# Second block rebuilt: gated convolution first, input normed ahead of the xb units, tokens stationary

## What was changed

The gated product (glu) now runs before the xb units, and C and z between the first of them. All single-pass units hold the tokens stationary (`row_unit`), with the columns of the weights spread over the column groups, so that no partial sums are left to add; transposes take the place of the folds. The input is normed before the xb products (`T2`), and the 4-tap convolution reads PSUM directly. The tap products, decays, turns and half of the state products stand between the xb units. The gated output is worked in two halves. The own weight units have a new plan of buffers: 16 of them are asked for by the end of the feed-forward, where it was 8, and 26 more stand in the load queue ahead of the tenth xb unit. The diff is cut; each "..." leaves lines out.

```diff
-O_C, O_GLU, O_Z, O_OUT, O_WQ, O_SK, O_WQ2, NO = 0, 4, 20, 28, 44, 52, 54, 62
...
+O_GLU, O_C, O_Z, O_OUT, O_WQ, O_SK, O_WQ2, NO = 0, 16, 20, 28, 44, 52, 54, 62
...
+        LANDS = [("l_glu0", O_GLU, 8), ("l_glu1", O_GLU + 8, 8), ("l_c", O_C, 4), ("l_z", O_Z, 8),
+                 ("l_o0", O_OUT, 6), ("l_o1", O_OUT + 6, 8), ("l_o2", O_OUT + 14, 2), ("l_q0", O_WQ, 8), ("l_sk", O_SK, 2), ("l_q1", O_WQ2, 8)]
...
-            e.wait_ge(s["meta_h"], 1)
-            e.wait_ge(s["meta_l"], 1)
-            first_pair(U_XB, [ps[xb_bank(n)][:, 0:SEQ] for n in range(2)], 3, XH, XL)
-            for m in range(2, 12):
-                if m >= 6:
-                    e.wait_ge(s["xb"], m - 5)
-                h_unit(U_XB + m, ps[xb_bank(m)][:, 0:SEQ], C272)
-                if m == 2:
-                    tile_sum(4, SQ2, 4, 1, SEQ)
...
+            def row_unit(bank, x, w, first, last):
+
+                m = x.shape[1]
+                n = w.shape[1] * m // 128
+                for g in range(128 // m):
+                    t = e.matmul(ps[bank][m * g:m * g + m, 0:n], x, w[:, n * g:n * g + n], start=first, stop=last,
+                                 skip_group_check=True)
...
+            for u in range(O_C):
+                c = u % 8
+                if u == 0:
+                    e.wait_ge(s["pads"], 1)
+                if u in (0, 4):
+                    e.wait_ge(s["xg"], u // 4 + 1)
+                if c == 0:
+                    e.wait_ge(*landing(u))
+                row_unit(2 + u // 8, XG[:, c, :], ring(u), c == 0, c == 7).then_inc(s["own"], 1)
+                if u == 4:
+                    tile_sum(6, SQ2, 4, 1, LEFT + SEQ)
+                if u == 10:
...
+            def c_units():
+                e.wait_ge(s["sg"], 1)
+                e.wait_ge(*landing(O_C))
+                for n in range(4):
+                    for r in range(2):
+                        t = row_unit(2, XG[:, 2 * n + r, :], ring(O_C + n)[:, 512 * r:512 * r + 512], n + r == 0, n + r == 4)
+                    t.then_inc(s["own"], 1)
...
+            def z_units():
+                for c in range(8):
+                    if c == 0:
+                        e.wait_ge(*landing(O_Z))
+                    row_unit(3, XG[:, c, HALO:WIN], ring(O_Z + c), c == 0, c == 7).then_inc(s["own"], 1)
...
-            def tiled_unit(u, banks, x, c, n):
-
-                weights_own(own_number(u))
-                m = x.shape[1]
-                places = 128 // m
-                for half_ in range(2):
-                    at = m * ((c + half_ * places // 2) % places)
-                    t = e.matmul(ps[banks[half_]][at:at + m, :], x, ring(own_number(u))[:, 512 * half_:512 * half_ + 512],
-                                 start=c < places, stop=c >= n - places, skip_group_check=True)
-                t.then_inc(s["unit"], 1)
...
-            def fold(n, banks, src, sum_parts):
-
-                e.wait_ge(s["fo_a"], n + 1)
-                e.wait_ge(s["fo_v"], n + 1)
-                for m in range(8):
-                    out = ps[banks[m // 4]][:, WIDE * (m % 4):WIDE * (m % 4) + WIDE]
-                    t = e.matmul(out if src is GFOLD else wide(out), src[:, 128 * m:128 * m + 128], sum_parts,
-                                 start=True, stop=True)
...
+            def out_units(c0, c1):
+
+                for c in range(c0, c1):
+                    if c in (0, 6, 14):
+                        e.wait_ge(*landing(O_OUT + c))
+                    row_unit(7, CV[:, c, :] if c < 8 else YC[:, c - 8, :], ring(O_OUT + c), c == 0, c == 15).then_inc(s["own"], 1)
...
+            for n in range(12):
+                out = ps[xb_bank(n)][:, 0:SEQ]
+                if n >= 4:
+                    e.wait_ge(s["xc"], 6 * ((n - 4) // 2) + 6)
+                if n == 0:
+                    first_unit(U_XB, out, 3, lambda k: XH[:, k, :], lambda k: XL[:, k, :], s["nh"], s["nl"])
+                else:
+                    h_unit(U_XB + n, out, C272)
+                if n == 0:
+                    gate_turns()
+                    c_units()
+                if n == 1:
+                    c_turns()
+                    z_units()
+                if n == 2:
+                    z_turns()
+                    step_products()
+                if n == 3:
+                    step_sizes()
+                if n == 5:
+                    decay_sums()
+                if n == 6:
+                    decays(0)
+                    decays(1)
+                if n == 7:
+                    decays(2)
+                    c_times_b()
+                if n == 8:
+                    turn_inputs(0)
+                if n == 9:
+                    turn_inputs(1)
+                    e.wait_ge(s["lw"], 3)
+                    stat_sum(1, 7, 384, LNR[:, 1, :])
+                if n == 10:
+                    stat_sum(3, 7, 448, LNR[:, 0, :])
+                    mixed_states(0)
+                    mixed_states(1)
+            e.wait_ge(s["ln_s"], 1)
+            out_units(0, 4)
+            turn_inputs(2)
+            out_units(4, 8)
+            group_sums(0)
+            mixed_states(2)
+            turn_inputs(3)
+            e.wait_ge(s["yc"], 4)
+            out_units(8, 12)
+            mixed_states(3)
+            group_sums(1)
+            keep_warm(4, WARM_OUT, 256)
+            e.wait_ge(s["yc"], 8)
+            out_units(12, 16)
+
+            def row_turns(n, bank, src):
+
+                e.wait_ge(s["ro_a"], n + 1)
...
+            def query_units(b, bank):
 
                 for c in range(8):
-                    tiled_unit(U_GLU + 8 * half_ + c, (2, 3), XG[:, c, 0:GLU_ROWS], c, 8)
-
-            step_sizes()
-            e.wait_ge(s["window"], 2)
-            e.wait_ge(s["rs"], N_IN2)
-            for n in range(4):
-                own_unit(O_C + n, ps[4][:, WIDE * n:WIDE * n + WIDE], XG)
-            e.wait_ge(s["xb"], 12)
-            glu(0)
-            decay_sums()
-            e.wait_ge(s["pads"], 8)
-            fold(0, (0, 1), GFOLD, FOLDW[:, :])
-            glu(1)
-            e.wait_ge(s["cx"], 1)
-            z(0)
-            e.wait_ge(s["rr"], 2)
-            decays(0)
-            decays(1)
-            e.wait_ge(s["ga"], 4)
-            fold(1, (0, 1), GFOLD, FOLDW[:, :])
-            z(1)
-            z(2)
-            z(3)
-            decays(2)
-            for hf in range(2):
-                turn_inputs(0, hf)
-            c_times_b()
-            for k in range(1, 3):
...
-            raw_high(XH[:, :, N_META:SEQ], "mixw", 8)
+            for c in range(0, 8, 2):
+                e.wait_ge(s["xa"], 8 + c + 2)
+                e.activation(SQ2[:, c:c + 2, :], XP[:, c:c + 2, :], ACT.Square).then_inc(s["sq"], 1)
...
+            for c in range(8):
+                e.wait_ge(s["nt"], 8 + c + 1)
+                e.activation(XH[:, c, :], T2[:, c, :], ACT.Copy).then_inc(s["nh"], 1)
+            e.wait_ge(s["own"], O_GLU + 8)
+            e.wait_ge(s["gt"], 1)
+            e.activation(SGM, ps[2][:, :], ACT.Sigmoid, scale=RWZ[:, 0:1]).then_inc(s["sg"], 1)
...
-            for _ in raw_low(24, XH[:, :, N_META:SEQ], XL[:, :, N_META:SEQ], "mixw"):
-                pass
+                if c % 4 == 3:
+                    at = slice(c - 3, c + 1)
+                    e.wait_ge(s["xa"], 8 + c + 1)
+                    e.tensor_tensor(XG[:, at, 0:WIN], XP[:, at, bass.ds(first_own, WIN)], cols(V("mixw", c - 3, 4), WIN),
+                                    ALU.mult).then_inc(s["xg"], 1)
...
+            sum_tiles(3, SQ2, SQ_IN2, LEFT + SEQ)
+            e.tensor_copy(XSEL, XP[:, :, bass.ds(first_own, WIN)]).then_inc(s["xg"], 1)
+            e.wait_ge(s["rs"], N_IN2)
+            RIX = RSI[:, 544:544 + LEFT + SEQ]
+            e.reciprocal(RIX, RSI[:, 0:LEFT + SEQ]).then_inc(s["ri"], 1)
+            e.wait_ge(s["ri"], N_IN2)
+            own_row = RIX[0:1, bass.ds(first_own, WIN)]
+            e.wait_ge(s["riw"], 1)
+            e.tensor_copy(RIW[0:1, :, 0:WIN], rows(own_row, 2)).then_inc(s["riw"], 1)
+            e.tensor_copy(RIZ[0:1, :, :], rows(RIX[0:1, bass.ds(first_own + HALO, OWN)], 4)).then_inc(s["riw"], 1)
+            for c in range(11):
+                if c < 8:
+                    e.scalar_tensor_tensor(T2[:, c, :], XS[:, c, :], V("mixw", c), RIX[:, LEFT:LEFT + SEQ],
+                                           ALU.mult, ALU.mult).then_inc(s["nt"], 1)
+                if c >= 4 and c % 2 == 0:
+                    e.wait_ge(s["nh"], 24 + c - 2)
+                    e.tensor_tensor(XL[:, c - 4:c - 2, :], T2[:, c - 4:c - 2, :], XH[:, c - 4:c - 2, :],
+                                    ALU.subtract).then_inc(s["nl"], 1)
...
-                e.tensor_tensor(XB[:, m, 3:3 + SEQ], ps[xb_bank(m)][:, 0:SEQ], RIP[:, LEFT:LEFT + SEQ],
-                                ALU.mult).then_inc(s["xb"], 1)
...
+                        e.scalar_tensor_tensor(XO[:, i, k:SEQ], ps[xb_bank(n)][:, 0:SEQ - k], V("scw", 4 * i + 3 - k),
```

(120 more changed lines are left out.)

823 lines of the change are left out of this document (359 added, 464 removed).

## The program it belongs to

```python
h = jnp.concatenate([meta, x], axis=1)                 # 16 meta tokens + 256 tokens
u = rmsnorm_2(h, norm_mix_w)
proj = u @ w_in                                        # z 1024 | xbc 2048 | dt 16 | conf 2 x 1024
z, xbc, dt_raw, conf_in = jnp.split(proj, ...)
# ssd_mixer
xbc = silu(causal_depthwise_conv(xbc, conv_w, conv_b)) # 4 taps
y = ssd_chunked(...)                                   # decays exp(segsum(dt * a)); (C B) * decay * dt, times x
y = (y + D * x) * silu(z); y = grouped_rmsnorm(y) * norm_w
# conformer_conv
h2 = causal_depthwise_conv(a * sigmoid(g), conv_w, conv_b)  # 31 taps
y_conf = silu(layernorm(h2))
h = h + concat([y_ssd, y_conf]) @ w_out
h = h + peer_ffn(rmsnorm_2(h, norm_ffn_w), ...)        # query product, two scores, top 16 of 256,
                                                       # gathers of 4 KB rows of w_down and w_up
return rmsnorm_2(h, norm_final_w)[:, N_META:]
```

## Where the time went without the edit

| | us |
|---|---|
| median of 3 runs (lowest, highest) | 609.48 (609.33, 610.03) |
| the profiled execution, its own time | 610.85 |
| span of its slowest core (cores 599.0 to 609.0) | 609.0 |
| PE / DVE / ACT / POOL busy in the span | 520.5 / 346.0 / 256.8 / 109.3 |
| chain that ended last: PE / DVE / issue / DMA | 62% / 13% / 11% / 6% |
| granted TensorE clock, mean of the slowest core | 0.874 |
| moved by DMA | 125.90 MB, mean 207 GB/s |

### Its profile

One profiled execution on the slowest core, in us unless ns is written; L12 is line 12 of the kernel. 1 busy time (PEld: TensorE's weight loads), 2 busy tenths in 40 slices (PEclk: granted clock), 3 DMA queues, 4 the chain that ended last, 5 costly groups with the idle time before them and its releaser, 6 DMA issues.

```text
span 609.0 us, 8306 instructions; the slowest of 8 cores (599.0 to 609.0 us)
## 1 busy us (share of the span) xinstructions
PE 520.5 (85%) x3251; PEld 399.6 (66%) x3251; DVE 346.0 (57%) x631; ACT 256.8 (42%) x431; POOL 109.3 (18%) x111
## 2 busy tenths in 40 slices
PE   6999999999999999999999998999999912445255
PEld 2999877666899999988888898966883311000000
DVE  3885665444876666744454697515942540884163
ACT  5658644445855565634343663425520202120003
POOL 0100000000000000000000123147500065568450
PEclk8998999799999999999999998998778855555557
DMA  8854322133169886575555454699649679999992
GB/s 274 263 180 138 125 81 70 36 129 114 54 186 268 274 287 212 153 225 178 199 178 193 144 168 150 211 328 343 225 139 309 217 211 312 311 304 326 325 336 91
DMA packets 35464, 125.90 MB, mean 207 GB/s; under 512 B 4226, under 2 KB 5122, under 8 KB 35298
## 3 DMA queue, kind: packets, MB, share of 16 engines
q1 hardware_dynamic: 25778, 91.14, 46.8%
q0 software_dynamic: 9216, 33.56, 17.2%
q10 hardware_dynamic: 432, 0.69, 0.3%
HBM read 125.24 MB, written 0.13 MB: 206 GB/s over the span
## 4 chain that ended last, share of the span: by engine, by line
PE 62%; DVE 13%; issue 11%; DMA 6%; another core or an unknown queue 3%; ACT 2%; POOL 1%; DVEq 0%; SPq 0%; ACTq 0%; POOLq 0%
PE ps L431 7%; PE ps L432 7%; PE ps L433 7%; PE ps L725 5%; PE ps L723 5%; PE ps L724 5%; PE ps L851 2%; PE ps L976 2%; DMA spare<-in_w_up,plain 2%; DVE W L1390 2%; PE ps L619 2%; PE ps L770 2%; DMA DEEP<-in_w_up,plain 2%; DVE plain L1659 1%
## 5 line engine op out<-in xcount | busy, mean ns | idle before, releaser
L1390 DVE TENSOR_TENSOR W<-raw,W 128x1024 fp32r<-128x1024 f32 x101 | 122.8, 1223 | 94.7 <-ACT W L1005 94.6
L1005 ACT ACTIVATE W<-raw 128x1024 fp32r<-128x1024 f32 x105 | 110.1, 1054 | 88.3 <-PE ps L725 50.2
L431 PE MATMUL ps<-XH,W 128*128 128x256 f32 (+1 forms) x360 | 104.3, 290 | 2.4 <-DVE W L1390 2.4
L432 PE MATMUL ps<-XL,W 128*128 128x256 f32 (+1 forms) x360 | 103.9, 289 | 0.0
L433 PE MATMUL ps<-XH,W 128*128 128x256 f32 (+1 forms) x360 | 103.2, 287 | 0.0
L431 PEld LDWEIGHTS ps<-XH,W 128*128 128x128 f32 x360 | 69.6, 193 | 3.6 <-issue 2.6
L433 PEld LDWEIGHTS ps<-XH,W 128*128 128x128 f32 x360 | 70.0, 194 | 0.0
L432 PEld LDWEIGHTS ps<-XL,W 128*128 128x128 f32 x360 | 69.6, 193 | 0.0
L1994 POOL MEMSET plain<- 128x36 f32 x1 | 0.1, 138 | 322.6 <-DVE X L1570 322.6
L976 PE MATMUL ps<-DEEP,plain 128*32 128x512 f32 x60 | 23.8, 1037 | 33.0 <-DVE plain L1927 15.9
L725 PE MATMUL ps<-W,F1L 128*128 128x512 f32 x128 | 50.6, 396 | 0.0
(11 more groups left out here) (332 smaller groups left out, 1039.8 us busy)
## 6 DMA issues: line engine op xcount, KB each, us to landing
raw<-in_w_ff SPq DMA_DIRECT2D x64, 512.0 KB, 4.5
DEEP<-in_w_own SPq DMA_DIRECT2D x32, 512.0 KB, 8.7
spare<-in_w_own SPq DMA_DIRECT2D x18, 512.0 KB, 11.2
raw<-in_w_in SPq DMA_DIRECT2D x17, 512.0 KB, 4.8
raw<-in_w_xb SPq DMA_DIRECT2D x12, 512.0 KB, 3.3
raw<-in_w_own SPq DMA_DIRECT2D x12, 512.0 KB, 5.0
raw<-in_w_out SPq DMA_DIRECT2D x8, 512.0 KB, 3.3
raw<-in_w_kv SPq DMA_DIRECT2D x4, 512.0 KB, 3.5
```

The costliest lines, as they stand in the source:

```text
L431: e.matmul(out, wh, xh, start=first, stop=False, skip_group_check=shared)
L432: e.matmul(out, wh, xl, start=False, stop=False, skip_group_check=shared)
L1005: e.activation(parts_at(u)[0], source(u), ACT.Copy).then_inc(s["hi"], 1)
L1390: e.tensor_tensor(low_, source(u), high_, ALU.subtract).then_inc(s["lo"], 1)
```

## Timing with the edit

The kernel now needs 1.2% less time.

The changed kernel took 602.18 us (median of 4 runs, 601.38 to 604.37); the kernel before, on the same chip, 609.75 us. The ratio is 0.9878, with a 95% interval of 0.9849 to 0.9908: 7.4 us faster (609.75 x 0.0122). The forecast was 582.5 us, so some 20 us of the forecast gain are missing.

What follows compares the result with a forecast made beforehand. The prediction took PE to bound the kernel from the feed-forward's end to the second block's new input. Net work 13 us, overlap 10 and queries 4 were taken off: 609.5 - 13 - 10 - 4 = 582.5 us, range 566 to 600.

Steps and rivals of the forecast that it cites:

- the earlier norm: Ahead of the xb products: norming the input first was to cost little, some 2 us.
- the overlap term: Among the xb units: tap products and layer norm overlapping them was to take away a further 10 us.
- the other way for the time to end: Late C and z weights and DVE queue stall PE 2.5 us per xb unit, clock 1.2 GHz: 613 us; slower 0.08.
- The series behind the last xb unit: After the last xb unit: taps through last output units run in series, some 12 us with PE hardly filled.
- late z weights and a crowded DVE: In the stretch up to the second input: weights landing late for z and a crowded DVE may cost 3 us.
- idle time before: In the old stretch: PE idle time and warming products that are removed, about 5 us set against the added series.
- C and z with the tokens stationary: C and z products: 27.2 us busy becomes 3.5 us for C and about 4 for z, saving about 19 us.
- Folds into transposes: Folds of 4.8 and 4.3 us become transposes of about 3 us, saving 6 us.
- The gated product fills the time of the norm: Before the xb units: sixteen glu units, 14 us and not shortened, fill the time of the input's squares, root and norm.
- The query part saves 4 us without folds: From the second input to the first gather, 20.0 us before: queries were to shorten by 4 us without folds.
- the gathers keep their 120 us: From the first gather on: the gather phase, about 120 us, was to keep its length.

## Afterwards

### Why the prediction was wrong

Said was 582.5 us from 609.5: 23 us off the stretch from the end of the feed-forward to the second block's new input, and 4 us off the query part. Measured were 7.4 us in all.

**The main cause.** The change took some 16 us of work off TensorE in that stretch, and new waits with a lower clock ate nearly all of it. In two traces from one chip the stretch took 122.3 us before and 121.4 us after, as medians of the cores. TensorE's idle time in it rose from 6.4 to 16.9 us, and its mean clock fell from 0.96 to 0.92 of full speed. Take off the idle time, and the clock's loss by a rough estimate (length times one less the clock, so 4.9 and 9.7 us), and there are left about 111 us of work before and 95 us after: 16 us gained, 15 lost again. The proof is the kernel with the waits closed (useless products in them, no table loads in ScalarE, earlier loads): 110.2 us with 11.6 us of added work, clock 1.00, 2.6 us idle, and the kernel 13 us faster than the changed one (ratios to the kernel before of 0.9678 and 0.9892). Less its idle time and its added work, that stretch holds 96 us, which bears out the 95. With the useless products alone in the changed kernel the ratio was 0.9758.

**Which step failed.** For the stretch the forecast added up 23 us of work saved (25 less 2 for the earlier norm), took off 10 us for waits (12 and 3 less 5) and put on 10 us for overlap. Measured, by the estimate above, were 16 us of work, 10.5 us more idle time and 5 us more lost to the clock. So of the 22 us that are missing, 10 are the overlap term, 7 are work that was over-sized, and 5 are the clock, which was not in the sum.

**Point by point.**

- *Overlap of tap products and layer norm with the xb units takes away a further 10 us.* This is the step that failed most. No row stood behind the term, and there was not as much idle time to take away: TensorE was idle for 5.7 and 6.4 us in the whole stretch before (medians of two traces), of which 5 were already counted as given back. Where TensorE is the bound, work on other engines costs no time to begin with; moved under the xb units it gained nothing that the traces show, and put its chains in TensorE's way. Without this term the forecast would have been 592.5 us.
- *The clock.* It was named in the other way for the time to end (stalls of 2.5 us at each xb unit from late weights and a long DVE queue, 613 us), and not in the sum. That way was right in kind, though most of the waits came from ScalarE and were fewer: on the slowest core the clock was 0.54 for the 7.3 us behind a wait of 2.5 us. The Trainium skill, page "TensorE: Matmul & The Clock Gate", section "Loop structure matters more than you think", says that the order of the work decides whether matmuls keep the full clock, and that a long wait for DMA between them loses it. The trace agrees in kind, with its 0.54, though the wait ahead of it was a short one and not for DMA.
- *The series behind the last xb unit costs 12 us, late z weights and a crowded DVE 3 us, and idle time before gives back 5 us.* The net, 10 us, is near the 10.5 us by which the idle time grew, but that is luck, as the waits are elsewhere. The 23 us behind the last xb unit have 4.5 us idle; between the xb units TensorE waits 2.5 us for the step sizes (two table loads in that chain), 3.2 us for a silu (one table load), 1.5 and 1.4 us for copies out of PSUM, and 0 to 5.3 us for z's weights; ahead of the first xb unit it waits 2.4 us for the sum of squares. With the table loads gone, the waits for the step sizes, for that silu and for the one ahead of the output units fell from 2.48, 3.15 and 2.94 us to 0.60, 1.73 and 1.52 us (one core of each kernel), and the time to 0.9752 of the kernel before.
- *C and z with the tokens stationary save 19 us.* Right mechanism, too large: 23.8 us became 7.3 us, and part of the 23.8 us was at a lower clock; at full clock on both sides it is 14.8 us, as an estimate. The 27.2 us that the forecast started from were read on a core whose clock was 0.85 in that stretch. The Trainium skill, page "TensorEngine Tiling (Array Packing)", section "Theoretical Speedup", allows up to 4 times where the small dimension is at most 32. The trace agrees: at C's rate (7.38 us for 64 products) z's eight units would have taken 14.8 us before, and they took 3.66 us after, 4.0 times less, though the two orders of work differ in more than the tiling.
- *Folds into transposes, 6 us.* Too large: the three folds in the stretch took 2.00, 1.92 and 2.00 us, and the four sets of turns in their place take about 1.8 us, so 4 us. The 9.1 us that it started from held a fourth fold, 2.39 us, which stands in the query part, so that one was counted twice.
- *The gated product fills the time of the norm, which costs 2 us more.* Nearly: from the end of the feed-forward to the first xb unit it is 23.6 us at full clock against 4.9 us; the gated product's 14.6 us are moved there, and 4 us are new, 3 of them idle.
- *The query part saves 4 us without folds, the gathers keep their 120 us.* Right in size: 20.0 and 19.4 us became 16.0 and 16.1, and from the first gather to the end every trace of every kernel had 118.6 to 120.9 us as the median of its cores. The mechanism was right in part only, so the size is partly luck. The one fold there took 2.0 us at full clock, and the turns in its place take 0.9 us. The rest is something else: on four cores the query part before ran at a clock of 0.81 and after at 1.00, and on those at full clock TensorE waited before for weights that had not landed, for 2.85 us in all on one core, where in the changed kernel they have landed (DMA's share there fell from 0.70 to 0.02 on the slowest cores). With ten useless products in the query part it took 20.4 us and the gathers began that much later.

Of the 7.4 us the query part is the surest share, 3.3 to 4 us. The stretch before it gives 0.9 to 1.7 us; the rest, 1.7 to 3.4 us, stands in the traces ahead of the end of the feed-forward and is open.

### What to carry to other kernels

When work moves under a busy engine, list each wait that the engine's own queue gets by the move, with the chain behind it (table loads, copies, small operations), before counting any gain from overlap: an engine that works in order paid here for each of them, and TensorE paid again with its clock. A gain from overlap cannot be larger than the idle time that the bounding engine has; here 15 us were counted on 6 us. Only what leaves the bounding engine counts, and its price is read at the clock of its row. A few products that nobody reads, put into the waits, tell in one run whether a stretch suffers from its clock: here they made the kernel faster by 1.1 to 1.3% with 11.6 us more work.

### What the runs showed of the hardware

- Behind waits of 2.48, 3.15 and 2.94 us the clock was 0.54 over the next 7.3 us, 0.69 over 5.5 us and 0.55 over 3.5 us, on one core in one execution. Behind a wait of 5.29 us it was 0.78 over the next 7.3 us, and full in the 15.4 us from 381.3 us on. So the longest wait did not cost the most.
- A lower clock also came with no wait: 0.81 for 7 us in which TensorE was busy throughout, on four of eight cores in one execution, and 1.00 in the same window on another core. What brings it on is open.
- To remove a wait can leave the time as it was: with no core waiting for z any more the stretch kept a clock of 0.88 and took 123.0 us, against 124.6 us where three cores waited.
- Exponentials followed by a logarithm took two table loads of 1.28 us each, 1.9 us apart.
- Chips differ by more than the change is worth: the kernel before took 609.75, 619.49 and 612.19 us on three of them, and on the second the feed-forward ended at 344 to 346 us instead of 337 to 341.
